# Banks and order of work in four places of a convolution and retention block: retention fillers, key sums, context states, first mixed products

### What does this kernel compute?

```python
xm = rmsnorm(x, norm_w[l]) * (1.0 + sc_x) + sh_x
cm = rmsnorm(ctx, norm_w[l]) * (1.0 + sc_c) + sh_c
parts_x, (qx, kx, vx) = split_heads(xm @ w_in[l], rotary=True)
parts_c, (qc, kc, vc) = split_heads(cm @ w_in[l], rotary=False)
s_f, s_b = ctx_final_states(kc, vc, lg[0], lg[1])
ret_x = bidir_retention(qx, kx, vx, lg[0], lg[1], s_f, s_b)
...
h, bg, cg, za, zb, ga, gb = parts
conv_out = dwconv_centred(cg * h, conv_w, conv_b)
y_a = (jax.nn.silu(za) * bg * conv_out) @ w_a
ret_n = retention_groupnorm(ret, gn_w, h.dtype)
y_b = (jax.nn.silu(zb) * ret_n) @ w_b
return (jax.nn.sigmoid(ga) * y_a + jax.nn.sigmoid(gb) * y_b) @ w_out
...
x = x + g_x * y_x
return rmsnorm(x, final_norm_w)
```

### Which lines change?

In `fillers`, the second filler of chunks 1 to 3 goes to bank 5 and stands behind the transposes of the chunk before (place 2) and no longer ahead of them (place 1). The 16 key sums run as 14 ahead of the last accumulation `g_acc(7)` and two behind it. In the context, the last value product goes ahead of `g_mm(7, 2)`, the wait for all eight parts of `gT` becomes a wait for each part inside the first head, and ScalarE takes the squares of the next rows behind the affine, the last value copy and `gshift(7)`. In the mixed products, `ga` takes banks 4 and 5 and `wa` takes banks 2 and 3, the other way around than before (the last output tile's banks follow), and the first `wa` waits for 13 products of the convolution at its first matmul and for 15 at its eighth, no longer for 15 at the start.

```diff
--- before.py
+++ after.py
@@ -88,8 +88,8 @@
         if n < 4:
             qbank[n + 2] = 5
             b = PAIRS[(2 * n + 2) % 3]
-            e = [g + (b[i % 2],) if g else None for i, g in enumerate(early[n])]
-            fill[n] = [[e[0]], [e[1]], [], [], []] if n else [[e[0], e[1]], [], [], [], [e[2]]]
+            e = [g + ((b[0], 5 if n else b[1], b[0])[i],) if g else None for i, g in enumerate(early[n])]
+            fill[n] = [[e[0]], [], [e[1]], [], []] if n else [[e[0], e[1]], [], [], [], [e[2]]]
         else:
             if n < NCH - 2:
                 qbank[n + 2] = bank()
@@ -415,15 +415,19 @@
                 okey(2 * p + 1, 3)
                 if p:
                     g_acc(p - 1)
+            def ksum_acc(c):
+                return e.matmul(pf(2), lhsT=onesb, rhs=kfo[c], start=(c == 0), stop=(c == 15))
+
+            empty(2)
+            for c in range(14):
+                ksum_acc(c)
             g_acc(7)
             for k in range(4):
                 held[4 + k] = (("gT", G_ORDER.index(k) + 1),)
 
 
-            empty(2)
-            for c in range(16):
-                ins = e.matmul(pf(2), lhsT=onesb, rhs=kfo[c], start=(c == 0), stop=(c == 15))
-            ins.then_inc(S["ksum_mm"], 1)
+            ksum_acc(14)
+            ksum_acc(15).then_inc(S["ksum_mm"], 1)
             held[2] = (("ksum", 1),)
 
             def g_mm(k, b):
@@ -454,8 +458,8 @@
             ckey(1, 7)
             cval(1, 0, 4)
             tok_t(OWN)
+            cval(1, 1, 5)
             g_mm(7, 2)
-            cval(1, 1, 5)
             empty(6, 7)
             e.wait_ge(S["kfc"], 2)
             e.wait_ge(S["cv_sb"], 4)
@@ -466,10 +470,11 @@
             ins.then_inc(S["kvc"], 1)
             held[6] = held[7] = (("F0", 1), ("R0", 1))
             empty(3, 4)
-            e.wait_ge(S["gT"], 8)
             for h in range(8):
                 o = pf(3 + h // 4)[:, (h % 4) * 128:(h % 4 + 1) * 128]
                 for k in range(8):
+                    if h == 0:
+                        e.wait_ge(S["gT"], k + 1)
                     ins = e.matmul(o, lhsT=gT[:, k, h * 64:h * 64 + 128], rhs=wv[:, k, h * 128:(h + 1) * 128], start=(k == 0), stop=(k == 7))
             ins.then_inc(S["gst"], 1)
             held[3] = held[4] = (("R0", 2),)
@@ -691,7 +696,7 @@
                 tb, ct = MIX[i]
                 s0 = 2 * (ct // 2)
                 c2 = (ct % 2) * 128
-                b = 2 + i % 2
+                b = 4 + i % 2
                 if tb == 0 and ct % 2 == 0:
                     e.wait_ge(S[f"slab{s0 // 2}"], 96)
                 empty(b)
@@ -702,13 +707,15 @@
                 tb, ct = MIX[i]
                 s0 = 2 * (ct // 2)
                 c2 = (ct % 2) * 128
-                b = 4 + i % 2
-                if i == 0:
-                    e.wait_ge(S["A"], 15)
-                if tb == 2 and ct == 0:
-                    e.wait_ge(S["A"], 16)
+                b = 2 + i % 2
                 empty(b)
-                mm8(b, lambda k: slab[s0][:, k, c2:c2 + 128], lambda k: bufA[:, k, tb * 512:(tb + 1) * 512]).then_inc(S["wa_mm"], 1)
+                for k in range(8):
+                    if i == 0 and k in (0, 7):
+                        e.wait_ge(S["A"], 13 if k == 0 else 15)
+                    if tb == 2 and ct == 0 and k == 7:
+                        e.wait_ge(S["A"], 16)
+                    ins = e.matmul(pf(b), lhsT=slab[s0][:, k, c2:c2 + 128], rhs=bufA[:, k, tb * 512:(tb + 1) * 512], start=(k == 0), stop=(k == 7))
+                ins.then_inc(S["wa_mm"], 1)
                 held[b] = (("td", i + 1),)
 
             def out(jx):
@@ -717,7 +724,7 @@
                 if jx == 0:
                     e.wait_ge(S["wo_s"], 2)
                 if jx == 15:
-                    for qt, b in enumerate(pp + (2, 3)):
+                    for qt, b in enumerate(pp + (4, 5)):
                         empty(b)
                         for k in range(8):
                             ins = e.matmul(pf(b)[:, 0:256], lhsT=mb[:, tb, k * 512 + j * 128:k * 512 + (j + 1) * 128],
@@ -839,10 +846,10 @@
             ckey(1, 7)
             gshift(6)
             cval(1, 0, 4)
-            squares(OWN + 1)
             affine(OWN)
             cval(1, 1, 5)
             gshift(7)
+            squares(OWN + 1)
             scaled(OWN + 1)
             e.wait_ge(S["kvc"], 1)
             e.activation(out=RF[0:64, 0:4, :], in_=pf(6)[0:64, :].rearrange("p (a b) -> p a b", a=4), func=AF.Copy)
@@ -1007,7 +1014,7 @@
                     e.wait_ge(S["A"], 16)
                 if i >= 3:
                     e.wait_ge(S["td"], i - 2)
-                e.activation(out=sg[i % 3], in_=pf(2 + i % 2), func=AF.Tanh, scale=0.5).then_inc(S["sg"], 1)
+                e.activation(out=sg[i % 3], in_=pf(4 + i % 2), func=AF.Tanh, scale=0.5).then_inc(S["sg"], 1)
 
             def squares_out(jx):
                 r, q = jx % 6, jx % 4
@@ -1356,13 +1363,13 @@
                 e.wait_ge(S["wa_mm"], i + 1)
                 if i >= 2:
                     e.wait_ge(S["mix"], i - 1)
-                e.scalar_tensor_tensor(out=td[i % 2], in0=sg[i % 3], scalar=1.0, in1=pf(4 + i % 2), op0=ALU.add, op1=ALU.mult).then_inc(S["td"], 1)
+                e.scalar_tensor_tensor(out=td[i % 2], in0=sg[i % 3], scalar=1.0, in1=pf(2 + i % 2), op0=ALU.add, op1=ALU.mult).then_inc(S["td"], 1)
 
             def residual(jx):
                 r = jx % 6
                 e.wait_ge(S[f"xn{r}"], 16 * (2 * (jx // 6) + 1))
                 if jx == 15:
-                    for qt, b in enumerate((6, 7, 2, 3)):
+                    for qt, b in enumerate((6, 7, 4, 5)):
                         o = qt * 256
                         e.wait_ge(S["out_mm"], 16 + qt)
                         e.tensor_tensor(out=xn[r][:, o:o + 256], in0=pf(b)[:, 0:256], in1=xn[r][:, o:o + 256], op=ALU.add).then_inc(S["res"], 1)
```

### What does the profiler show before the change?

The page is one execution under the profiler, slowest core; times in us unless marked ns, Lnnn a source line. Parts: engine busy times, 40 slices in busy tenths (PEclk is TensorE's granted clock), DMA queues, the critical chain, the costliest instruction groups (busy, mean ns, idle before and its releaser), DMA issues.

```text
span 889.8 us, 15092 instructions; the slowest of 8 cores (886.2 to 889.8 us)
## 1 busy us (share of the span) xinstructions
PE 820.3 (92%) x4872; PEld 406.9 (46%) x4872; DVE 454.1 (51%) x1090; ACT 391.3 (44%) x682; POOL 344.4 (39%) x372
## 2 busy tenths in 40 slices
PE   0089999999987899999999999999999999999996
PEld 0045445555544455555544444444444434444443
DVE  2457525777757866767634432444265411343336
ACT  3489746897556646556541221222222211122122
POOL 0137523665647854756510213212242233232333
PEclk9999999999999999999999999999999999999998
DMA  8988951230092000000220574346007170025153
GB/s 244 284 273 190 217 101 64 99 107 11 10 160 45 7 5 7 4 5 1 49 49 1 114 123 65 60 66 96 1 9 134 48 143 1 15 105 166 38 153 142
DMA packets 23426, 75.81 MB, mean 85 GB/s; under 512 B 2859, under 2 KB 9131, under 8 KB 21686
## 3 DMA queue, kind: packets, MB, share of 16 engines
q0 software_dynamic: 5328, 27.27, 19.4%
q1 hardware_dynamic: 18022, 47.59, 16.4%
HBM read 93.72 MB, written 8.39 MB: 115 GB/s over the span
## 4 chain that ended last, share of the span: by engine, by line
PE 87%; DMA 4%; DVE 4%; issue 2%; ACT 2%; SPq 1%; POOL 1%; DVEq 0%; POOLq 0%; ACTq 0%
PE P L350 71%; PE P L733 6%; DMA wt<-ada_w 4%; PE P L383 2%; PE P L432 2%; PE P L405 1%; DVE cm L1260 1%; PE P L493 1%; PE P L517 1%; PE P L595 1%; PE P L596 1%; PE P L604 1%; DVE tm L1288 1%; PE P L581 1%; DVE cm L1264 0%
## 5 line engine op out<-in xcount | busy, mean ns | idle before, releaser
L350 PE MATMUL P<-xmt,vb 128*128 128x512 bf16 x1280 | 284.8, 381 | 2.9 <-DVE wt L1340 2.0
L350 PEld LDWEIGHTS P<-xmt,vb 128*128 128x128 bf16 x1280 | 125.0, 98 | 154.0 <-issue 6.0
L350 PE MATMUL P<-wt,xmt 128*128 128x512 bf16 x688 | 160.4, 386 | 2.2 <-ACT xmt L790 2.2
L350 PE MATMUL P<-xmt,wt 128*128 128x512 bf16 x512 | 119.0, 379 | 3.7 <-ACT tm L934 3.5
L1528 POOL TENSOR_TENSOR kz<-tm,wt 128x1024 bf16<-128x1024 f32 x16 | 45.7, 2855 | 160.5 <-DVE wt L1340 160.5
L350 PEld LDWEIGHTS P<-wt,xmt 128*128 128x128 bf16 x688 | 66.5, 99 | 76.9 <-issue 7.4
L350 PEld LDWEIGHTS P<-xmt,wt 128*128 128x128 bf16 x512 | 48.9, 98 | 60.4 <-issue 5.5
L1359 DVE SCALAR_TENSOR_TENSOR tm<-tm,P 128x512 f32<-128x512 f32 x32 | 22.0, 687 | 89.8 <-PE P L350 89.8
L1508 POOL TENSOR_TENSOR cm<-cm 128x4 f32<-128x4 f32 x32 | 57.6, 1800 | 26.0 <-DVE cm L1270 26.0
L1544 POOL TENSOR_TENSOR st<-st,tm 128x512 bf16<-128x512 bf16 x32 | 39.7, 1241 | 68.1 <-DVE tm L1359 68.1
L1303 DVE TENSOR_TENSOR wt<-P,wt 128x512 f32<-128x512 f32 x32 | 22.1, 692 | 84.5 <-ACT wt L968 84.5
(11 more groups left out here) (178 smaller groups left out, 1178.7 us busy)
## 6 DMA issues: line engine op xcount, KB each, us to landing
kz<-x SPq DMA_DIRECT2D x24, 512.0 KB, 8.3
wt<-x SPq DMA_DIRECT2D x24, 512.0 KB, 4.8
vb<-w_conv POOLq DMA_DIRECT2D x16, 512.0 KB, 10.2
out<-wt SPq DMA_DIRECT2D x15, 512.0 KB, 3.4
st<-ada_w SPq DMA_DIRECT2D x2, 2048.0 KB, 14.2
wt<-ada_w SPq DMA_DIRECT2D x2, 2048.0 KB, 29.5
vb<-w_mix POOLq DMA_DIRECT2D x8, 512.0 KB, 12.0
cm<-rope SPq DMA_DIRECT2D x33, 64.0 KB, 3.5
```

Of the source, the lines that this page charges most:

```text
L350: ins = e.matmul(pf(b)[:, 0:wid], lhsT=lhs_(k), rhs=rhs_(k), start=(k == 0), stop=(k == 7))
```

### How long did it take before?

| | before |
|---|---|
| time, median of 3 runs | 890.14 us (890.0 to 892.16) |
| the profiled execution's own time | 891.35 us |
| its span on the slowest core | 889.8 us |
| spans of the 8 cores | 886.2 to 889.8 us |
| TensorE busy | 820.3 us (92%) |
| VectorE busy | 454.1 us (51%) |
| ScalarE busy | 391.3 us (44%) |
| GpSimd busy | 344.4 us (39%) |
| chain that ended last, TensorE's share | 87% |

### Did it help?

About level: a run takes 0.2% less time than it did.

The kernel after takes 889.16 us (median of 17 runs) against 890.80 us for the kernel before on the same chips: a ratio of 0.998, 95% interval 0.9973 to 0.9987. So 1.6 us went, where 4.0 us were forecast. The profiled execution of after took 888.73 us. Some executions ran in a slower state (2 of 17 of after, 3 of 17 of before); the medians are over all runs, the ratios and their intervals come from the other runs alone, so a ratio is not quite the quotient of two medians.

The account below looks back on a forecast made before the run. TensorE, busy for 92% of the span, was taken to bound the kernel. Key sums 1.3, context 1.8 and mixed products 1.7 sum to 4.8 us, less 0.8 us for retention's risk: 4.0 us, so 886.1 us, range 883.9 to 889.2.

Parts of the forecast that it names:

- The key sums: Key-sum accumulation: 14 key-sum matmuls put ahead cover TensorE's 1.16 us wait for GpSimd; about 1.3 us go.
- The context: Context's state products: waits of 0.84 us for the last value's copy and 0.78 us for the last gT vanish; about 1.8 us.
- The mixed products: First gate's 2.04 us wait for bank 2 and the slow 24 matmuls behind it: about 1.7 us go.
- The third gate's new wait for the tanh: Mixed products: third gate still waits for a tanh behind GpSimd's last product, starting near 717.0 in place of 719.0 us.
- Retention: Retention loop keeps its length, idle time gathers before the first filler: counted zero, with an estimated 0.8 us for risk.
- its sentence on the slower side: Retention's 1.49 us wait passes 2 us, clock falls in three chunks and at the third gate: 5.1 us lost, about 892 us.

### Why was the prediction wrong?

The main cause of the measured outcome: the edits to the key sums, the context and the mixed products gained 3.6 us on the mean of the eight cores, and the fourth, the new place of retention's second filler (a gate product that fills TensorE's time in a chunk), gave 2.25 us of it back through TensorE's clock. With that place alone put back the kernel took 886.1 us in place of 889.2 us, and with the new place kept but the idle time filled by eight extra matmuls in each of three chunks, 886.6 us. In the measured time, with retention's old plan (place and bank) the three other edits take the kernel from 890.8 to 886.1 us, 4.7 us, where the prediction added up 4.8 us for them. The new plan takes 3.0 us of that away, and 2.5 us when it is put alone into the kernel before; the prediction deducted 0.8 us.

- The key sums were right. The forecast was 1.3 us for hiding a 1.16 us wait for GpSimd behind 14 key-sum matmuls; the stretch is 1.28 us shorter on the mean of eight cores (1.28 to 1.59 us in the four traces that have this edit).
- The context was right. The forecast was 1.8 us for two waits of 0.84 and 0.78 us; 1.63 us went, and neither wait is in the trace of after.
- The mixed products were mis-sized for the mean core. The forecast was 1.7 us, from a wait of 2.04 us followed by 24 matmuls in 7.03 us in place of 5.34. (Over these 7.03 us the granted clock is 0.76; the 0.93 named with them is what the 24 us from 700 to 724 us give.) That was the slowest core's trace. On six of the eight cores the same wait was followed by the full rate. The row of core 4 in the kernel before, TensorE's timeline:

```profile
713.49 5.34 PE L350 MATMUL P<-xmt,vb 128*128 128x512 bf16 x24 [2.04 <-DVE wt L1340]
```

  On core 5, the one forecast from, the windows just behind the wait and later (columns: window, length, busy time and count of five engines, granted clock, DMA share, GB/s) show the clock at about half and then at full:

```profile
714.00:717.00 3.00, 3.00 (x9) 1.09 (x8) 0.00 (x0) 0.00 (x0) 3.00 (x3) 0.51 0.39 160
717.50:719.00 1.50, 1.50 (x9) 0.65 (x7) 0.00 (x0) 0.37 (x1) 0.77 (x2) 1.00 0.35 44
```

  So the stretch fell by 1.96 us on the two cores with the fall and by 0.28 us on the six without, 0.70 us in the mean. The metric takes the slowest core, though, and in both traces with the old mixed products the slowest core is one of the two with the fall. This points to more than 0.70 us in the measured time; how much, no run shows by itself. The third gate's new wait for the tanh, 1.76 us, was forecast, and on no core did the clock fall behind it (153.24 to 153.26 us on all eight).
- Retention is the step that failed. The prediction said that the loop over the chunks keeps its length and that the idle time gathers ahead of a chunk's first filler (the gate product that TensorE runs ahead of the chunk's outputs), and both hold: where the clock stays up, a first filler follows the last by 9.78 us, as before. It then counted "zero, with some risk", 0.8 us, and kept the fall of the clock for its sentence on the slower side. In the trace of after the waits ahead of the first fillers are up to 2.51 us, against 0.93 to 1.49 us before, and 13 of 24 first fillers meet the lower clock, against none. The stretch grew by 2.25 us. The mechanism of that slower case was the one that came, its size was not: it had 1.7 us in each of three chunks, 5.1 us, and one more fall at the third gate. The 13 falls cost 8 x 2.25 = 18 us over the eight cores, an estimated 1.4 us each, but they came at 13 of 24 places and not at the third gate. Too high there, the price was too low in the sum, where it stood as a risk of 0.8 us.

With these sizes the sum on the mean of the eight cores is 1.28 + 1.63 + 0.70 - 2.25 = 1.36 us. Against the forecast of 4.0 us that is 1.45 us less for retention, 1.00 us for the mixed products, 0.17 us for the context and 0.02 us for the key sums. The measured medians differ by 1.64 us, and the mean of the eight spans by 1.75 us, of which 0.42 us lies ahead of the first edited line.

The Trainium skill, page "TensorE: Matmul & The Clock Gate", Part 1 on the clock gate, says that the granted clock has only a full and a half level, and that the gate's watch runs free of the kernel, so that the same kernel can see different numbers of slow matmuls. The traces agree: short windows behind a wait in which the clock does not change show 0.50 or 1.00, and one and the same 2.04 us wait was followed by the lower level on two cores of eight, in two traces. Its section "HAM oscillation" tells of a loop whose DMA wait makes the next burst of matmuls start cold, and of a cost that is paid at each burst again. Here the wait is for other engines and not for DMA, 13 of 24 bursts paid, and together they took 2.25 us of each core's time in the mean.

### What carries over to other kernels?

Count TensorE's waits one by one, not their sum: where a loop is paced by other engines, taking away a small wait moves its time into the next one, and one long wait can cost more than two short ones, since the clock may fall behind it (here behind 13 of 19 waits of 2.10 to 2.51 us, and behind none of 29 of 0.93 to 1.68 us at the same place). Work that is thrown away, put into such a wait, gave the time back here; needed work there was not tried. What one core shows behind a wait is one draw: read the other seven before it is put into a sum, and keep in mind that the metric takes the slowest.

### What did the runs show of the hardware that was not expected?

Behind the retention waits of 2.10 to 2.51 us the clock mostly fell when the work had begun again: in the slowest core of after it stood at 1.00 in the 2 us of the wait and the 0.5 us behind it, and at 0.50 from 1 us behind it. By the clock records of the eight cores 12 of the 13 falls came 0.0 to 1.1 us behind the end of the wait, one 0.1 us ahead of it. Behind the wait of 4.03 us in chunk 1 the clock fell on all eight cores of both kernels, from 1.6 us ahead of the wait's end to 1.3 us behind it. Behind shorter waits, whether it falls differs from core to core: 13 of 19 waits of 2.10 to 2.51 us in retention, 2 of 8 waits of 2.04 us at the mixed products, and on none of eight cores behind the later wait of about 1.76 us there. And 24 matmuls that add no result, put into the waits, made the kernel 2.5 us faster (889.16 to 886.64 us).
